# Two elementwise products of the z gate taken from VectorE to GpSimd in three of four state-space groups

## What was changed

For groups 0, 1 and 2 GpSimd does both products, on the same tiles. It waits for the sigmoid (`z_exp`), multiplies, waits for the four blocks of the state-space output (`y_read`), multiplies again and releases ScalarE's square (`yz_ready`). VectorE leaves both out, and before it overwrites the sigmoid's tile in the next group it waits for GpSimd's first product (`z_read`). Group 3 is as before.

```diff
+             "z_read": ("masks_ready", 1)}
...
             for grp in range(SG):
                 q = gq[grp % 2]
+                if grp < 3:
+                    zg = zT[:, 4 * grp:4 * grp + 4, :]
+                    pool.wait_ge(ev("z_exp"), after["z_exp"] + grp + 1)
+                    g.tensor_tensor(zg, zg, zt, ALU.mult).then_inc(ev("z_read"), 1)
+                    g.drain()
+                    pool.wait_ge(ev("y_read"), after["y_read"] + 4 * grp + 4)
+                    g.tensor_tensor(zg, zg, q[:, 0:4, :], ALU.mult).then_inc(ev("yz_ready"), 1)
                 pool.wait_ge(ev("ysq_ready"), after["ysq_ready"] + grp + 1)
...
             def ssm_x(g, at):
                 ck = (1, 2, 0)[at]
                 dve.wait_ge(ev("xt_done"), after["xt_done"] + 3 * g + at + 1)
+                if g and at == 0:
+                    dve.wait_ge(ev("z_read"), after["z_read"] + g)
...
                 conf_taps(TAPS[g][4])
-                z_silu(g, zt)
-                gated(g)
                 conf_taps(TAPS[g][5])
```

More of the change, by code:

```diff
@@ L132 @@
              "xt_half": ("probs_ready", 2), "y_done": ("scores_done", 8), "y_read": ("ex12_ready", 2),
-             "ysq_added": ("ffn_pad", 2), "ysq_ready": ("aT_ready", 2), "z_exp": ("gate_ln", 1)}
+             "ysq_added": ("ffn_pad", 2), "ysq_ready": ("aT_ready", 2), "z_exp": ("gate_ln", 1),
+             "z_read": ("masks_ready", 1)}
 def two_blocks(nc, a, out):
```

## What the kernel has to compute

```python
z = proj[..., OFF_Z:OFF_XBC]
...
y = bidir_ssd(xs, dt_raw, ssm_dt_bias[l], ssm_a_log[l], Bs, Cs, ssm_d[l]).reshape(b, Lt, SSM_INNER)
y = rms_norm_2(y * jax.nn.silu(z), w_ssm_norm[l])
branch_ssm = jnp.einsum('btc,cd->btd', y, w_ssm_out[l])
```

## The kernel as it stood

| what | value |
|---|---|
| time, median of 3 executions | 1855.8 us (1855.26 to 1858.89) |
| profiled execution: its time, its span | 1853.99 us, 1852.3 us |
| TensorE busy in the span | 1730.8 us (93%) |
| VectorE, ScalarE, GpSimd busy | 708.3, 585.2, 32.1 us |
| 580 to 620 us: TensorE, VectorE, ScalarE busy | 38.68, 38.81, 26.68 us of 40 |
| 620 to 660 us: the same | 38.21, 38.77, 17.73 us of 40 |
| 660 to 700 us: the same | 39.87, 38.45, 25.15 us of 40 |
| 700 to 740 us: the same | 40.00, 38.85, 15.24 us of 40 |
| 740 to 765 us: the same | 22.31, 24.33, 24.78 us of 25 |

### One profiled run, no edit

How to read it: one execution, slowest core, us unless ns; L and a number is a source line. 1 busy time by engine, 2 the same in 40 slices (tenths; PEclk the granted TensorE clock), 3 DMA queues, 4 the chain that set the end, 5 groups by cost and what they waited for, 6 DMA issues and landing times.

```text
span 1852.3 us, 21253 instructions
## 1 busy us (share of the span) xinstructions
PE 1730.8 (93%) x8458; PEld 1003.0 (54%) x8458; DVE 708.3 (38%) x1361; ACT 585.2 (32%) x1023; POOL 32.1 (2%) x58
## 2 busy tenths in 40 slices
PE   9988899999999999999999998989889899899898
PEld 8867788887778787788622322322223222233232
DVE  2565366612759999961221111121111211121112
ACT  1253222201374564760133331233222322223222
POOL 4000000000000000000000000000000000000000
PEclk9999999999999999999999999999999999989999
DMA  5320344443453334357769999999999999999996
GB/s 184 122 80 2 114 159 149 155 154 110 162 185 114 140 137 162 114 206 270 305 267 433 429 429 430 427 434 427 432 429 428 429 429 433 427 431 430 430 428 279
DMA packets 36015, 523.47 MB, mean 283 GB/s; under 512 B 3992, under 2 KB 4184, under 8 KB 5336
## 3 DMA queue, kind: packets, MB, share of 16 engines
q1 hardware_dynamic: 34704, 511.75, 67.5%
q10 hardware_dynamic: 1224, 10.50, 1.6%
HBM read 521.12 MB, written 1.12 MB: 282 GB/s over the span
## 4 chain that ended last, share of the span: by engine, by line
PE 51%; DMA 31%; DVE 12%; DVEq 3%; ACT 2%; issue 1%; ACTq 0%; SPq 0%
DMA arena<-in_experts 30%; PE psum L563 11%; PE psum L1147 9%; PE psum L1119 7%; PE psum L898 6%; PE psum L873 4%; DVE arena L2012 4%; PE psum L980 3%; DVE arena L2000 2%; PE psum L1129 2%; PE psum L623 1%; DVEq L2014 1%; PE psum L644 1%; PE psum L857 1%; DMA arena<-in_panels 1%
## 5 line engine op out<-in xcount | busy, mean ns | idle before, releaser
L1147 PE MATMUL psum<-arena 128*34 128x512 f32 x2048 | 473.8, 615 | 58.3 <-DMA arena<-in_experts 32.1
L1147 PEld LDWEIGHTS psum<-arena 128*34 128x34 f32 x2048 | 140.4, 114 | 364.5 <-issue 335.8
L898 PE MATMUL psum<-arena 128*128 128x272 f32 x1344 | 315.6, 394 | 1.6 <-DVE arena L2220 1.6
L1645 DVE SCALAR_TENSOR_TENSOR arena<-psum,arena 34x512 f32<-34x512 f32 x64 | 44.2, 690 | 693.6 <-ACT arena L1217 693.6
L898 PEld LDWEIGHTS psum<-arena 128*128 128x128 f32 x1344 | 255.4, 191 | 57.0 <-DVE arena L2220 2.1
L1119 PE MATMUL psum<-arena 128*34 128x512 f32 x1024 | 243.5, 630 | 11.2 <-DMA arena<-in_experts 10.2
L563 PE MATMUL psum<-arena 128*128 128x256 f32 x992 | 217.4, 381 | 0.0
L563 PEld LDWEIGHTS psum<-arena 128*128 128x128 f32 x992 | 188.9, 191 | 28.8 <-issue 1.8
L1119 PEld LDWEIGHTS psum<-arena 128*34 128x34 f32 x1024 | 64.3, 117 | 177.8 <-issue 174.7
L1608 ACT ACTIVATE arena<-psum 34x512 f32<-34x512 f32 x64 | 37.9, 593 | 333.8 <-PE psum L1147 333.8
L2012 DVE SCALAR_TENSOR_TENSOR arena<-arena 128x272 f32<-128x272 f32 x240 | 112.1, 528 | 3.9 <-issue 0.4
(11 more groups left out here) (417 smaller groups left out, 1437.6 us busy)
## 6 DMA issues: line engine op xcount, KB each, us to landing
arena<-in_experts SPq DMA_DIRECT2D x56, 4096.0 KB, 41.5
arena<-in_experts SPq DMA_DIRECT2D x80, 2048.0 KB, 41.6
arena<-in_panels SPq DMA_DIRECT2D x91, 1024.0 KB, 4.8
arena<-in_down_panels SPq DMA_DIRECT2D x8, 1408.0 KB, 6.0
arena<-scr ACTq DMA_DIRECT2D x4, 2176.0 KB, 9.0
out<-arena SPq DMA_DIRECT2D x4, 256.0 KB, 2.0
arena<-in_x_cols ACTq DMA_DIRECT2D x1, 548.0 KB, 5.3
arena<-in_x_cols SPq DMA_DIRECT2D x1, 544.0 KB, 4.7
```

The source lines that it names most:

```text
L898: ins = mm(pair[k][:, b, 0:T], slot8[k][:, c, b * P:(b + 1) * P], src[:, c, :], start=c == 0, stop=c == DC - 1)
L1147: ins = mm(psum[lo:lo + CAP, p % 2, :], xg[:, c, :], r_up[t % RING][:, c, :], start=c == 0, stop=c == DC - 1)
```

## Timing with the edit

The kernel needs nearly the same time, 0.28% more.

The changed kernel took 1859.9 us (median of 15 executions), the kernel before 1855.26 us in the same sessions. The ratio is 1.0028, with a 95% interval of 1.0018 to 1.0039: slower by about 5.2 us (the two medians differ by 4.6). Both profiled executions had practically the same mean granted clock, 0.967 after and 0.966 before.

A forecast was written before the change was run, and what follows sets the result against it. VectorE was taken to bound the kernel: six GpSimd products cost it 13.1 us and save 7.8, 5.3 us more, nearly all of 5 us reaching TensorE at group 3. Forecast 1860.6 us, slower by 0.26%, range 1855.5 to 1864.5.

The forecast's parts named there:

- The main cause: VectorE in groups 0 to 2: GpSimd's six products cost it 13.1 us and relieve it of 7.8, 5.3 us more.
- VectorE sets the pace in the state-space groups: VectorE busy some 38.8 of each 40 us; its lateness near 762 us goes into the end through TensorE.
- GpSimd's work isn't free for VectorE: Among VectorE's taps: 1088 elements on GpSimd cost VectorE about 2.2 us, against 1.29 us for the product itself.
- no new wait between VectorE, GpSimd and ScalarE adds to it: Groups 0 to 2: taps behind the sigmoid's argument outlast a 3.4 us product; ScalarE's squares come about when before.
- Two sizes that were off and cancelled: GpSimd's products among the taps: each lasts about 3.4 us and costs VectorE about 2.2 us.

## Review

### Why the prediction was right

The prediction was 1860.6 us, slower by 0.26% than the 1855.8 us known then; measured were 1859.9 us against 1855.26, slower by 0.28% (0.18 to 0.39%).

**The main cause.** VectorE loses more time to GpSimd's products than it was relieved of. A product of 128x1088 takes 1.29 us on VectorE. On GpSimd it takes 2.5 to 2.6 us, and for about 2.25 us of this VectorE's taps, which have two inputs in SBUF, stand still: 14 taps took 10.86 us with two products beside them and 6.36 us with none. Six products cost 6 x 2.25 = 13.5 us and save 6 x 1.29 = 7.8, which leaves VectorE 5.7 us later. (A tap is one multiply-add of 128x272 in the other branch's convolution.) In the stretch from the gate's argument in group 0 to the last x scaling in group 3 the changed kernel took 183.9 us against 178.0, 5.9 us more, and the whole kernel some 5 us more. By groups the loss was 2.1, 2.0 and 1.7 us, where the prediction had about 1.8 for each.

**That VectorE sets the pace in the state-space groups**, so that what it gains or loses there reaches the end, was right. With the six products left out altogether, and no load on GpSimd in their place, the kernel took 1849.92 us, 0.31% under the kernel before in the same sessions. So the offload as it was meant had some 5 us to win.

**That GpSimd's work isn't free for VectorE** was right too. The prediction read it from the additions of squares, the only elementwise work that GpSimd did in these groups: with 1088 columns of them beside twelve taps, these took 7.54 us instead of 5.36. Put beside the old program as pure ballast, six products of 128x1056 whose results nobody used made the kernel 0.6% slower (1866.28 us), with 14 taps at 10.69 us. The two halves add up: leaving the products out shortened the stretch by 5.1 us, the ballast lengthened it by 10.6, and their sum of 5.5 is close to the 5.9 that the change did. The ballast cost less than 6 x 2.2 = 13 us, since it pushed group 2's additions of squares beside VectorE's x scaling, which reads PSUM and was not slowed by them (2.49 us), and the twelve taps that they had slowed before took 5.36 us.

**That no new wait between VectorE, GpSimd and ScalarE adds to it** was right: the trace of the changed kernel shows VectorE waiting for GpSimd nowhere, and ScalarE's squares wait less for GpSimd's second product than they had for VectorE's.

**Two sizes that were off and cancelled.** The prediction took a product for 3.4 us at the additions' pace, with 2.2 us of it lost to the taps, two thirds. The product took 2.5 us, and the taps were blocked for nine tenths of it. The sum went by the loss for each element, 2.2 us for 1088, and that came out at 2.25. The prediction gave no reason for going by elements and not by GpSimd's busy time; by busy time the same additions would make 1.6 us of a product of 2.5, and only some 2 us of the whole change. That the choice was the right one was in part luck.

**What kind of conflict it is.** With five memsets in place of each pair of ballast products, 5.38 us of GpSimd in the same place, the taps kept their 6.36 us and the kernel its time (ratio 1.0001, 0.9987 to 1.0016). So it is not any instruction on GpSimd that blocks: a product, which reads two inputs, does, and a memset, which only writes, does not. Nor are only the taps blocked: in the changed kernel two additions of squares came beside two instructions of VectorE's decay tables, both with two inputs in SBUF, which took 1.93 and 2.36 us instead of 1.22 each. That the reading and not the arithmetic blocks, no run here shows by itself. The Trainium skill says that it is the reading: its page "SBUF — State Buffer", section "Who interferes with whom", has it that "A DVE instruction with two SBUF inputs contends with a GpSimd instruction that reads SBUF", and not with one that only writes, and calls the shared pair of ports an exclusive lock. By that rule of the Trainium skill a tap that comes second waits until the product ends; the trace agrees, with holes of about 2.25 us for products of 2.5. The Trainium skill's page "GPSIMD Engine Reference", section "Engine selection", puts elementwise work with two inputs at about twice VectorE's time; here it was 2.5 us to 1.29.

### What to carry to other kernels

Before elementwise work goes from a busy VectorE to an idle GpSimd, look in the trace for any GpSimd instruction that already runs beside VectorE's instructions with two inputs in SBUF, and compare these with their like at other times: the difference is the price, and it can exceed the time saved (here 2.25 us against 1.29 for each product). Memsets on GpSimd, which only write, cost nothing here, nor did additions beside the x scaling, which takes one input from PSUM (2.49 us beside them, 2.48 without). To find out whether an offload can win, run its two halves apart: the work left out, and the work added as ballast that nobody waits for.

### What the runs showed of the hardware

Busy times show only part of the block. In the changed kernel's third group the hole of the first product lies mostly in VectorE's drain (2.67 us instead of 0.41), that of the second in the next taps (3.07 us for two instead of 0.83). The groups by line spread it: the mean of the 240 taps rose only from 528 to 576 ns, while the longest single tap went from 1584 to 2751 ns.

One product of 1088 columns took GpSimd 2.5 us, two additions of 544 columns 2.7 to 3.5 us (1.34 to 2.14 us each). Whether the operation, a fixed cost of each instruction or a wait of GpSimd's own makes the difference, no run here tells.
